# Operands at one address phase in SBUF, and expert weights laid out by pairs of row blocks

## What was changed

The gap ahead of the aligned left-side tiles now ends at 256 modulo 512 bytes and no longer at a multiple of 128. Two right-side tiles, the T5 bias tile and the attention's query and key tiles, get a gap of their own. The two expert weight tensors become one, laid out on the host so that for each expert and pair the 8 KB that go to one SBUF partition lie together; a pair still covers one range of 1 MB, as it did before, but in partition order. A small routing tile is dropped, its contents written over its source.

```diff
--- before.py
+++ after.py
@@ -77,12 +77,23 @@
     return (nc.sbuf_base + 31) // 32 * 32
 
 
+LINE, PHASE = 512, 256
+
+
 def align(nc, c, name):
 
 
-    gap = -next_address(nc) % 128
+    gap = (PHASE - next_address(nc)) % LINE
     if gap:
         c.enter_context(nc.sbuf_tensor(name, [P, gap // 4], F32))
+
+
+def align_right(nc, c, name, size):
+
+
+    gap = (nc.sbuf_top - size - PHASE) % LINE
+    if gap:
+        c.enter_context(nc.sbuf_tensor(name, [P, gap // 4], F32, side="right"))
 
 
 def multiply(pe, out, lhs, rhs, after_first=None):
@@ -994,6 +1005,7 @@
         sb = lambda n, s, d=F32: c.enter_context(nc.sbuf_tensor(n, s, d, side="right"))
         self.parts = {n: [] for n in ("q", "kh", "kl", "qc")}
         self.shared, self.shared_at = [], []
+        align_right(nc, c, "at_gap_t5", 2 * NH * BAND * 4)
         self.t5 = sb("at_t5", [P, 2 * NH, BAND])
         self.t5_at = nc.sbuf_top
         self.far = sb("at_far", [P, NH])
@@ -1008,6 +1020,7 @@
         self.add(nc, c, (0, 1))
 
     def add(self, nc, c, numbers):
+        align_right(nc, c, f"at_gap_qk{numbers[0]}", 2 * 4 * T * 4)
         both = c.enter_context(nc.sbuf_tensor(f"at_qk{numbers[0]}", [P, 2, 4, T], FR, side="right"))
         self.shared.append(both)
         self.shared_at.append(nc.sbuf_top)
@@ -1829,10 +1842,9 @@
 
 
 def load_pair(sp, a, ring, slot, e, j):
-    view = a["w_expert_up" if j < UP_PAIRS else "w_expert_down"].rearrange("e (k p) f -> e p k f", p=P)
-    k = (j if j < UP_PAIRS else j - UP_PAIRS) * PAIR
-    src = view[e] if isinstance(e, int) else view[bass.ds(e, 1)].rearrange("a p k f -> p (a k) f")
-    sp.dma_start(ring.raw[slot][:, :, :], src[:, k:k + PAIR, :]).then_inc(ring.w_loaded[slot], 16)
+    view = a["w_expert"]
+    src = view[e] if isinstance(e, int) else view[bass.ds(e, 1)].rearrange("a j p f -> (a j) p f")
+    sp.dma_start(ring.raw[slot][:, :, :].rearrange("p k f -> p (k f)"), src[j]).then_inc(ring.w_loaded[slot], 16)
 
 
 def split_high(act, ring, slot, r):
@@ -1856,7 +1868,6 @@
         rank4 = sb("rt_rank4", [P, GROUPS])
         rank8 = sb("rt_rank8", [P, PER_GROUP])
         gs = sb("rt_gs", [P, NT, GROUPS])
-        gsc = sb("rt_gsc", [P, NT, GROUPS])
         goh = sb("rt_goh", [P, NT, GROUPS])
         m0 = sb("rt_m0", [P, NT, 1])
         m1 = sb("rt_m1", [P, NT, 1])
@@ -2107,7 +2118,7 @@
             find_next(1)
             step(dve.tensor_copy(pos[:, :, :], posf[:, :, :]))
             dve.wait_ge(e_done, 2)
-            step(dve.tensor_reduce(gsum[:, :, :], gsc[:, :, :], AX, ALU.add))
+            step(dve.tensor_reduce(gsum[:, :, :], gs[:, :, :], AX, ALU.add))
             step(dve.reciprocal(pg[:, :, :], gsum[:, :, :]))
             step(dve.tensor_scalar(rsum[:, :, :], rinv[:, :, :], 1.0, None, ALU.add))
             step(dve.reciprocal(rsum[:, :, :], rsum[:, :, :]))
@@ -2315,7 +2326,7 @@
                 split_high(act, ring, p, p % RING)
 
             act.wait_ge(d, marks["group"])
-            act.activation(gsc[:, :, :], gs[:, :, :], ACT.Exp).then_inc(e_done, 1)
+            act.activation(gs[:, :, :], gs[:, :, :], ACT.Exp).then_inc(e_done, 1)
             for p in IN_ROUTE[:3]:
                 high_in_route(p)
             act.wait_ge(d, marks["ratio"])
@@ -2596,6 +2607,9 @@
     w_r = np.concatenate([np.asarray(inputs["w_router_group"])[0], np.asarray(inputs["w_router_expert"])[0],
                           zeros(P - GROUPS - EXPERTS)], 1)
     b_r = np.concatenate([np.asarray(inputs["b_router_group"])[0], np.asarray(inputs["b_router_expert"])[0]])
+    in_pairs = lambda m, n: np.asarray(m)[0].reshape(EXPERTS, n, PAIR, P, D).transpose(0, 1, 3, 2, 4)
+    w_expert = np.concatenate([in_pairs(inputs["w_expert_up"], UP_PAIRS), in_pairs(inputs["w_expert_down"], DOWN_PAIRS)],
+                              1).reshape(EXPERTS, PAIRS, P, PAIR * D)
     arrays = {
         "x": np.asarray(inputs["x"]).reshape(NT, P, D),
         "norm_mix_g": np.asarray(inputs["norm_mix_g"]).reshape(1, D),
@@ -2607,8 +2621,7 @@
         "ffn_gain_cols": np.asarray(inputs["norm_ffn_g"]).reshape(KC, P).T,
         "norm_ffn_g": np.asarray(inputs["norm_ffn_g"]).reshape(1, D),
         "w_router": rows(w_r), "b_router": b_r.reshape(1, 36),
-        "w_expert_up": np.asarray(inputs["w_expert_up"])[0],
-        "w_expert_down": np.asarray(inputs["w_expert_down"])[0],
+        "w_expert": w_expert,
     }
     return {n: np.ascontiguousarray(v) for n, v in arrays.items()}
 
```

## The program it belongs to

```python
h = rms_norm(x, norm_mix_g)
proj = h @ w_in                      # q, k, v of four mixers, indexer, 4 * 1024 gate columns
...                                  # sliding window, forgetting, stick-breaking, top-k sparse attention
merged = (g_swa * (o_swa @ wb[0]) + g_fox * (o_fox @ wb[1])
          + g_sb * (o_sb @ wb[2]) + g_dsa * (o_dsa @ wb[3]))
x = x + merged @ w_out
h2 = rms_norm(x, norm_ffn_g)
# hierarchical_moe: top-1 group of 4, then top-2 of its 8 experts; blocks of 128 rows of one expert
def expert_block(xi, e):
    gu = xi @ w_up[e]                # 1024 x 1024
    g, u = jnp.split(gu, 2, axis=-1)
    return (jax.nn.silu(g) * u) @ w_down[e]   # 512 x 1024
x = x + scattered, gated sum of the blocks
```

## Baseline

| what | before |
| --- | --- |
| time, median of 3 | 1760.59 us |
| the profiled execution's own span | 1762.1 us |
| TensorE busy | 1686.9 us (96%) |
| TensorE weight loads | 1403.6 us (80%) |
| VectorE busy | 1283.1 us (73%) |
| ScalarE busy | 886.9 us (50%) |
| GpSimd busy | 355.9 us (20%) |
| DMA packets | 110225, 361.71 MB, mean 205 GB/s |
| DMA packets of the hardware queue | 96644, 339.38 MB |
| chain that ended last | sync queue 15% of the span, of which 14% at the expert loads; TensorE 14% |

### Its profile

How to read it: one execution, slowest core, us unless ns; L and a number is a source line. 1 busy time by engine, 2 the same in 40 slices (tenths; PEclk the granted TensorE clock), 3 DMA queues, 4 the chain that set the end, 5 groups by cost and what they waited for, 6 DMA issues and landing times. The chain is left out here.

```text
span 1762.1 us, 25342 instructions
## 1 busy us (share of the span) xinstructions
PE 1686.9 (96%) x8669; PEld 1403.6 (80%) x8671; DVE 1283.1 (73%) x1687; ACT 886.9 (50%) x1123; POOL 355.9 (20%) x293
## 2 busy tenths in 40 slices
PE   7999999999999999999999999689999999999996
PEld 5887888787888877899987788568888888877774
DVE  4024888699999807877648853488888888888884
ACT  6115662211111114677751111478778877777774
POOL 3111122332222210010000000174222221321221
PEclk9999999999999998999999999899999999999998
DMA  5325333422222437446508645489999999999993
GB/s 197 98 101 155 108 130 133 159 99 96 96 96 96 125 92 163 106 115 137 149 17 266 204 153 204 198 307 378 364 365 355 362 354 356 357 349 352 367 367 86
DMA packets 110225, 361.71 MB, mean 205 GB/s; under 512 B 18379, under 2 KB 22475, under 8 KB 110144
## 3 DMA queue, kind: packets, MB, share of 16 engines
q1 hardware_dynamic: 96644, 339.38, 55.8%
q0 software_dynamic: 13504, 21.28, 4.8%
HBM read 315.51 MB, written 62.91 MB: 215 GB/s over the span
## 5 line engine op out<-in xcount | busy, mean ns | idle before, releaser
L1843 DVE TENSOR_TENSOR ex_wl<-ex_raw,ex_wh 128x2048 fp32r<-128x2048 f32 x192 | 436.9, 2289 | 79.4 <-ACT ex_wh L1839 78.2
L1839 ACT ACTIVATE ex_wh<-ex_raw 128x2048 fp32r<-128x2048 f32 x192 | 367.4, 1916 | 109.8 <-DMA ex_raw<-in_w_expert_up 52.4
L91 PE MATMUL gs_banks<-hT_hi,gs_wh 128*128 128x512 f32 x512 | 199.8, 390 | 2.5 <-POOL gs_wl L779 1.3
L93 PE MATMUL gs_banks<-hT_hi,gs_wl 128*128 128x512 f32 x512 | 199.2, 389 | 0.0
L92 PE MATMUL gs_banks<-hT_lo,gs_wh 128*128 128x512 f32 x512 | 199.2, 389 | 0.0
L835 ACT ACTIVATE gs_wh<-gs_raw 128x1024 fp32r<-128x1024 f32 x30 | 31.8, 1061 | 253.2 <-PE gs_banks L93 253.2
L899 DVE MATCH_REPLACE8 selm<-sg_top,selm 128x512 f32<-128x512 f32 (+5 forms) x160 | 138.6, 872 | 0.0
L895 DVE MAX8 sg_top<-selm 128x8 f32<-128x512 f32 (+5 forms) x160 | 133.9, 876 | 0.0
L1693 PE MATMUL at_ops<-at_v,at_pT 128*128 128x65 f32 (+1 forms) x984 | 126.6, 272 | 0.0
L1693 PEld LDWEIGHTS at_ops<-at_v,at_pT 128*128 128x128 f32 x984 | 121.7, 194 | 0.9
L779 POOL TENSOR_TENSOR gs_wl<-gs_raw,gs_wh 128x1024 fp32r<-128x1024 f32 x30 | 73.0, 2436 | 238.6 <-ACT gs_wh L835 238.6
(11 more groups left out here) (363 smaller groups left out, 3681.6 us busy)
## 6 DMA issues: line engine op xcount, KB each, us to landing
ex_raw<-in_w_expert_up SPq DMA_DIRECT2D x128, 1024.0 KB
ex_raw<-in_w_expert_down SPq DMA_DIRECT2D x64, 1024.0 KB
gs_raw<-in_w_gate SPq DMA_DIRECT2D x32, 512.0 KB, 3.4
gatesT<-sg_go SPq DMA_DIRECT2D x32, 512.0 KB, 2.6
selm<-gatesT SPq DMA_DIRECT2D x32, 512.0 KB, 4.4
at_qk<-qkh SPq DMA_DIRECT2D x52, 256.0 KB
at_qk<-qkl SPq DMA_DIRECT2D x44, 256.0 KB
gs_raw<-in_w_qk SPq DMA_DIRECT2D x17, 512.0 KB, 4.9
```

The source lines that it names most:

```text
L91: pe.matmul(out, a_hi, b_hi, start=(k == 0), stop=False)
L93: last = pe.matmul(out, a_lo, b_hi, start=False, stop=(k == len(lhs) - 1))
L1839: act.activation(ring.wh[r][:, :, :], ring.raw[slot][:, :, :], ACT.Copy).then_inc(ring.w_high, 1)
L1843: dve.tensor_tensor(ring.wl[r][:, :, :], ring.raw[slot][:, :, :], ring.wh[r][:, :, :].bitcast(F32), ALU.subtract).then_inc(ring.w_low, 1)
```

## On the chip

The kernel now needs 0.76% less time.

The changed kernel takes 1746.91 us (median of 4 runs, 1744.39 to 1747.94), against 1761.67 us before it on the same occasion: 14.8 us less, a ratio of 0.9924 with a 95% interval of 0.9907 to 0.9942. Forecast were 1754 us and a range of 1737 to 1766.

The account below looks back on a forecast made before the run. The prediction took DMA engines and TensorE as both near their limit in the expert stage. From 1760.6 us it subtracted 5 us for better loads and 1.5 us for matmul spacing, giving about 1754 us, range 1737 to 1766 us.

Parts of the forecast that it names:

- both terms of the sum, 5 and 1.5 us: Expert stage: 5 us from better loads returning idle TensorE time; 1.5 us from closer spacing of matmuls.
- the forecast's own way to the slower side: Expert products space out 0.004 us more through memory contention: 9 us, ending at 1769 us; slower by over 0.3% had chance 0.17.
- both the DMA engines and TensorE were near their limit in the expert stage: Expert stage: DMA engines 0.99 busy at 357 GB/s, TensorE busy all 200.00 us from 1300 to 1500 us.
- a quicker load is mostly returned as a longer wait for a slot: Expert loads: the sync queue's 63.6 us of slot waits mean consumers partly hold the loads, so quicker loads mostly wait longer.
- better loads return a third of 14.5 us of idle TensorE, 5 us: From 1140 to 1720 us TensorE idles 14.5 us; better loads could return perhaps a third, 5 us.
- the expert matmuls' spacing could give 1 to 2 us: Expert up and down products: removing the whole 0.004 us of extra spacing would give 9 us; 1 to 2 us counted.
- the streamed weights lie where they lay: Projection, gate and expert loops: most streamed operands lie behind whole kilobytes, so the gap code does not move them.
- the attention's products may give 1 to 2 us more: Attention: its products may give as little again as the 1 to 2 us of spacing, being a small part of its work.

## Afterwards

### Why the prediction was right, and where its sizes were off

The forecast was 1754 us, faster, with a range of 1737 to 1766 us. Measured were 1746.91 us, 14.8 us less than before, where 6.6 were forecast. The direction is right; that the time lies in the range is owed to a range of 29 us, because both terms of the sum, 5 and 1.5 us, were less than half of the 11.9 and 3.3 us that the two parts of the change gave. The range's ends were not worked out from terms, and the forecast's own way to the slower side ended at 1769 us, outside it.

**The main cause is the weight layout: alone it took the kernel from 1760.97 to 1749.08 us (11.9 us), for the greater part by bringing each partition's 8 KB in one DMA packet and not in two.** With the same layout but landing in runs of 4 KB the kernel took 1758.95 us, a ratio of 0.9978 to before against 0.9928 with whole runs. The loop over the expert blocks, from its first to its last down product, lasted 557.8 us before, 554.5 with the new layout in runs of 4 KB, and 546.0 with whole 8 KB. So 8.5 of its 11.8 us go with the packet length; the cause of the other 3.3 stays open between the order in HBM and the placing of the raw slots. The granted clock is not the cause: it was 1.00 in the loop with and without the layout, and at one mean clock of 0.986 runs with the layout alone took 1750.6 us and runs without it 1760.6.

**That both the DMA engines and TensorE were near their limit in the expert stage: right.** Before, the DMA engines were 0.99 busy at 357 GB/s between 1300 and 1500 us, and afterwards 0.99 busy at 375 GB/s. Missed was that TensorE set the pace early in the loop and the loads set it late.

**That a quicker load is mostly returned as a longer wait for a slot: this step failed.** It rested on the sync queue's 63.6 us of waits for free slots between 1200 and 1700 us. 60.2 of them lie before 1300 us and only 3.4 after. The 12 raw slots were full at first, then consumption outran supply: ScalarE waited 4.2 us for up weights between 1300 and 1500 us and 34.2 between 1540 and 1700, where TensorE started 89 or 90 matmuls in 20 us instead of 94. Such a wait summed over a stage hides that the bound changed within it.

**That better loads return a third of 14.5 us of idle TensorE, 5 us: mis-sized; they returned 11.9 us.** Two things were missed. First, in the starved part there was nothing to discount: what the supply withheld there came back whole. Second, idle time undercounts a stall of pipelined matmuls. A matmul is on record for 0.39 us and the next normally starts 0.23 us later, so the first 0.16 us of each stall look busy. Between 1540 and 1700 us TensorE was idle for 5.4 us, but 703 matmuls ran where 744 run with the layout alone; 41 matmuls at 160 us for 744 are 8.8 us. Behind 1700 us came one more wait of 2.9 us, for the activation product. Together that is an estimated 11.7 us, close to the 11.8 by which the loop became shorter.

**That the expert matmuls' spacing could give 1 to 2 us: the matmuls did get closer, but it gave nothing.** With the experts' own tiles put back at 384 modulo 512 bytes, 932 matmuls started in 200 us in place of 950, as before the change; and the kernel took 1745.32 us, no more than with them at 256. With the gaps alone and the old layout the loop lasted 559.3 us against 557.8: matmuls that start sooner only use up the filled slots sooner. The forecast had it right that the streamed weights lie where they lay; it is the stationary activations that moved, from 384 to 256.

**That the attention's products may give 1 to 2 us more: they gave nothing, and the gaps' gain lies in a place that the forecast did not name.** It is also not in the forecast's sum, which has 1.5 us for all matmuls. At the same granted clock of 0.83 in the first 20 us of attention the mixers lasted 254.0 us with the old addresses and 254.1 with the new. The gaps alone gave 3.3 us (1757.67 against 1760.97), and it is merge, output projection and norm that took 201.0 us on average with them and 204.4 without; their weights lie in tiles that the attention used. So 11.9 us of layout and 3.3 us of gaps stand for the 14.8 us of both.

**The way to the slower side, more contention from longer source runs or from operands on one shared phase, did not happen**: with the layout alone the up products stay at 394 to 395 ns, while the DMA moves 374 GB/s, and with the operands at the shared phase they are at 389 to 391.

On packet length, the Trainium skill ("DMA: Bandwidth & Descriptors", section "Why small descriptors are slow (HBM only)") tells of a fixed cost of a few cycles per packet inside the engine, and of a fixed descriptor overhead. The runs here agree in kind: the same 8 KB took 332 to 337 ns of an engine in one packet, 345 to 348 ns in two and 362 ns in four. The same page ("Specifications") puts the smallest transfer for full rate at 512 bytes. Here even 4 KB was some 4% short of 8 KB, so the measurement decides. The sum of all DMA traffic, gathers and scatters included, reached 375 GB/s; the sync queue's part of it was 69.39 MB in 200 us, 347 GB/s.

### What to carry to other kernels

Where a loop lives on a deep ring of loads, look at it in short slices, by matmuls started and by waits for free slots, before you discount a faster load: the ring hides the true bound until it has run empty. Lay streamed weights out so that what goes to one partition is one run in HBM and one run in SBUF; at a DMA share of 0.99, packets of 8 KB in place of 4 KB were worth 4 to 5% of the rate (374 or 375 GB/s against 357 to 361). Speed up the engine behind a supply limit only together with the supply.

### What the runs showed of the hardware that was not expected

- A DMA engine's time for 8 KB was 332 to 337 ns in one packet, 345 to 348 in two, 362 in four. The extra for each further packet is 8 to 16 ns, by quotients of busy share and packet count.
- The start of an operand in SBUF modulo 512 bytes shows in the matmul rate. With the experts' own tiles, the stationary activations among them, at 384 the up products were recorded at 394 to 396 ns and 932 matmuls started in 200 us; at 256 they were at 389 to 391 ns and 950 started. In the merge the streamed operand stayed at 256 and stationary tiles moved from 384 and 480 to 256: the starts came 227 ns apart where they came 231 to 233. The V products of the projection, whose streamed operand moved from 384 to 256, were at 398 to 402 ns in four kernels with the old addresses and at 393 to 398 in the three with the new. The merge points to the stationary operand; why its phase counts, and whether the streamed one's does, is not settled by these runs.
- The granted clock of the first 20 us of attention was anything from 0.57 to 0.83 in executions with identical addresses, after the same 2.54 us gap of TensorE, and the mixers lasted from 254.0 to 257.2 us with it. Between the traces before and after, 0.66 and 0.91, it made 5.2 us.
